# A decoder layer on eight cores: norm sums in column groups, x in smaller first pieces, two products of the chunk recurrence left out, another inverse root

### What is the reference?

```python
proj = x @ w_in                                   # q, k, v of both branches, z, beta, a, gates
o_att = dilated_window_attention(...)             # three head groups, merged by softmax sums
u = u0_ - einsum(wk_, s)                          # gated DeltaNet, chunk by chunk, s starts at 0
o = einsum(qd_, s) + einsum(attn_, u)
s = s * gl_ + einsum(kd_, u)
merged = gate[..., :D] * (o_att @ w_att_out) + gate[..., D:] * (o_dn @ w_dn_out)
h = LN1(alpha * x + merged @ w_o)
up = h @ w_up                                     # 1024 -> 2 x 2816
y = LN2(alpha * h + (gelu(dwconv3(a) + b) * gate) @ w_down)
```

### What does the change do?

The first tile of x comes in three column pieces, each with its own semaphore, and TensorE goes through them for both first units. The first chunk's state product is left out (the state is zero), its residual is the negated values, and the sample chunk's product with the identity is left out (its R is read where W was). The norm sums take four tiles at a time, each with 32 columns of `inv` into its own 32 output partitions of one bank; VectorE copies the bank to `quads`, and a product with `joins` (1/32) adds the four and spreads the sum. The inverse root is sqrt(v) times 1/v, corrected by 1.5 - 0.5 * sqrt(v)^2 / v, in place of 1/sqrt(v) with its correction. The up units go through eight banks. The diff, cut to its core:

```diff
 RAW = 6
-UP_BANKS = 6
+UP_BANKS = 8
...
         with ExitStack() as late:
-            inv = held(late, "inv", [P, P])
+            inv, joins, quads = held(late, "inv", [P, P]), held(late, "joins", [P, P]), held(late, "quads", [P, 4, LATE])
...
             var, root = held(late, "var", [P, LATE]), held(late, "root", [P, LATE])
+            spread_sq, spread = held(late, "spread_sq", [P, LATE]), held(late, "spread", [P, LATE])
...
             s = SEG0[FIRST["up"]]
-            return banks[(s % 2, 1 - s % 2, 3, 5, 6, 7)[i % UP_BANKS]]
+            return banks[(s % 2, 1 - s % 2, 3, 5, 6, 7, 2, 4)[i % UP_BANKS]]
+        def solved(n):
+            return sum(ch < CHUNKS for ch in ORDER[:n + 1])
...
             for n, (a, z) in enumerate(X_PIECES):
+                if n == 0:
+                    for i, (c0, w) in enumerate(WIDE):
+                        sp.dma_start(x[:, 0, c0:c0 + w], I["xT"][:, 0, c0:c0 + w]).then_inc(x0_in[i], 16)
+                        if i == 0:
+                            first_weights(1, 0)
+                    first_weights(0, 1)
+                    continue
                 sp.dma_start(x[:, a:z, :], I["xT"][:, a:z, :]).then_inc(x_in[n], 16)
-                if n == 0:
-                    first_weights(1, 0)
-                    first_weights(0, 1)
-                elif n == 1:
+                if n == 1:
...
+                for i, (c0, w) in enumerate(WIDE):
+                    pe.wait_ge(x0_in[i], 16)
+                    for u in range(2):
+                        if i == 0:
+                            first_weights_arrived(u, 0)
+                        nc.tensor.matmul(bank_of(3 * u + i)[:, 0:w], weights(u, 0), x[:, 0, c0:c0 + w], start=True, stop=False)
                 for k in range(KT):
+                    if k == 0:
+                        continue
...
+            def solution(ch):
+                return R if ch == CHUNKS else W
...
                 ch = ORDER[n]
+                if n == 0:
+                    return
...
                 ch = ORDER[n]
+                if ch == CHUNKS:
+                    return
...
                 for hh in range(DN_H):
-                    lhs = LT[:, ch * DN_H + hh, :] if ch < CHUNKS else ident
-                    ins = nc.tensor.matmul(banks[5][:, hh * P:(hh + 1) * P], lhs, R[:, hh, :], start=True, stop=True)
+                    ins = nc.tensor.matmul(banks[5][:, hh * P:(hh + 1) * P], LT[:, ch * DN_H + hh, :], R[:, hh, :], start=True,
+                                           stop=True)
...
             def state_update(n):
-                pe.wait_ge(w_ready, n + 1)
+                if ORDER[n] == CHUNKS:
+                    pe.wait_ge(r_ready, n + 1)
+                else:
+                    pe.wait_ge(w_ready, solved(n))
                 for hh in range(DN_H):
-                    ins = nc.tensor.matmul(banks[5][:, hh * P:(hh + 1) * P], Kd[:, n % 2, hh, :], W[:, hh, :], start=True,
+                    ins = nc.tensor.matmul(banks[5][:, hh * P:(hh + 1) * P], Kd[:, n % 2, hh, :], solution(ORDER[n])[:, hh, :], start=True,
...
-            def mean_product(ln, n, k):
-                pe.wait_ge(hp_ready, ln * KT + k + 1)
-                if ln == 0 and k == 0:
-                    pe.wait_ge(inv_ready, 1)
-                rest = ln == 1 and k >= CENTRE_TILES
-                last = KT - 1 if ln == 0 or rest else CENTRE_TILES - 1
-                ins = nc.tensor.matmul(banks[3 if rest else 2][:, 0:n], inv[:], hp[:, k, 0:n], start=k == (CENTRE_TILES if rest else 0),
-                                       stop=k == last)
-                if ln == 1 and k == CENTRE_TILES - 1:
-                    ins.then_inc(centre_summed, 1)
-                if k == KT - 1:
-                    ins.then_inc(mean_done, 1)
-            def variance_products(n):
-                for k in range(KT):
-                    if k % LN_TILES == 0:
-                        pe.wait_ge(ln_sq, k // LN_TILES + 1)
-                    ins = nc.tensor.matmul(banks[4][:, 0:n], inv[:], sq[:, k, 0:n], start=k == 0, stop=k == KT - 1)
-                ins.then_inc(var_done, 1)
-            def last_squares_summed(part):
-                pe.wait_ge(ln_sq, LN_PARTS + part + 1)
-                for k in range(*LAST_PARTS[part]):
-                    ins = nc.tensor.matmul(banks[4][:, 0:LATE], inv[:], sq[:, k, :], start=k == 0, stop=k == KT - 1)
-                if part == len(LAST_PARTS) - 1:
-                    ins.then_inc(var_done, 1)
+            def quad_sums(bank, src, ks, last):
+                for k in ks:
+                    q = k % 4
+                    ins = nc.tensor.matmul(banks[bank][block_of(q), 0:LATE], inv[:, 0:Q], src[:, k, :], start=k < 4, stop=k + 4 > last)
+                if ks[-1] == last:
+                    ins.then_inc(quads_summed, 1)
+            def quads_joined(bank, n, stop):
+                pe.wait_ge(quads_taken, n + 1)
+                return nc.tensor.matmul(banks[bank][:, 0:LATE], joins[:], quads[:, n, :], start=True, stop=stop)
+            def tile_sum(bank, src, k, start, stop):
+                return nc.tensor.matmul(banks[bank][:, 0:LATE], inv[:], src[:, k, :], start=start, stop=stop)
+            def first_mean_quads():
+                pe.wait_ge(inv_ready, 1)
+                pe.wait_ge(hp_ready, CENTRE_TILES)
+                quad_sums(2, hp, (0, 1, 2, 3), 5)
+                quad_sums(2, hp, (4, 5), 5)
+            def first_squares_summed():
+                for ks in ((0, 1, 2, 3), (4, 5, 6, 7)):
+                    pe.wait_ge(ln_sq, ks[-1] // LN_TILES + 1)
+                    quad_sums(4, sq, ks, KT - 1)
+            def centre_quads():
+                pe.wait_ge(hp_ready, KT + CENTRE_TILES)
+                quad_sums(2, hp, (0, 1, 2, 3), 5)
+                quad_sums(2, hp, (4, 5), 5)
+            def last_squares_summed():
+                for ks in ((0, 1, 2, 3), (4, 5, 6)):
+                    pe.wait_ge(ln_sq, LN_PARTS + (2 if ks[0] == 0 else 4))
+                    quad_sums(4, sq, ks, KT - 2)
...
                 ins.then_inc(seg_done, 1)
-                if f:
-                    mean_product(0, LATE, f - 1)
+                if f == KT - 2:
+                    first_mean_quads()
...
                     taken(pe, SEG0[u] - 2)
+                elif i == 6:
+                    pe.wait_ge(raw_taken, 1)
+                elif i == 7:
+                    pe.wait_ge(var_ready, 1)
...
                         pe.wait_ge(hg_ready, k + 1)
-                        if k == KT - 1:
-                            mean_product(0, LATE, KT - 1)
+                        if k == KT - 2:
+                            quads_joined(2, 0, False)
+                            tile_sum(2, hp, KT - 2, False, False)
+                        elif k == KT - 1:
+                            tile_sum(2, hp, KT - 1, False, True).then_inc(mean_done, 1)
...
+                    if i == 2 and k == 3:
+                        quads_joined(4, 1, True).then_inc(var_done, 1)
...
                 if i == 1:
-                    variance_products(LATE)
+                    first_squares_summed()
...
+                        if f == KT - 1 and k == 3:
+                            quads_joined(2, 2, True).then_inc(centre_summed, 1)
...
                     if f == KT - 1 and n == 0:
-                        mean_product(1, LATE, KT - 2)
+                        pe.wait_ge(hp_ready, 2 * KT - 1)
+                        tile_sum(3, hp, KT - 2, True, False)
                     elif f == KT - 1 and n == 1:
-                        for part in range(len(LAST_PARTS) - 1):
-                            last_squares_summed(part)
-                if 0 < f < KT - 1:
-                    mean_product(1, LATE, f - 1)
-            mean_product(1, LATE, KT - 1)
-            last_squares_summed(len(LAST_PARTS) - 1)
+                        last_squares_summed()
+                if f == KT - 2:
+                    centre_quads()
+            pe.wait_ge(hp_ready, 2 * KT)
+            tile_sum(3, hp, KT - 1, False, True).then_inc(mean_done, 1)
+            quads_joined(4, 3, False)
+            pe.wait_ge(ln_sq, LN_PARTS + len(LAST_PARTS))
+            tile_sum(4, sq, KT - 1, False, True).then_inc(var_done, 1)
...
             def values_taken(n):
-                act.wait_ge(w_done, n + 1)
+                if ORDER[n] == CHUNKS:
+                    return
+                act.wait_ge(w_done, solved(n))
...
+            rooted_so_far = [0]
+            def spread_taken():
+                nc.scalar.activation(spread[:], var[:], ACT.Sqrt).then_inc(rooted, 1)
+                act.wait_ge(rooted, rooted_so_far[0] + 1)
+                nc.scalar.activation(spread_sq[:], spread[:], ACT.Square).then_inc(rooted, 1)
+                rooted_so_far[0] += 2
...
                 act.wait_ge(var_ready, 1)
-                nc.scalar.activation(root[:, 0:n], var[:, 0:n], ACT.Sqrt).then_inc(rooted, 1)
+                spread_taken()
...
                 ch = ORDER[n]
```

(34 more changed lines are left out.)

### What did one profiled run look like?

How to read it: one execution, slowest core, us unless ns; L and a number is a source line. 1 busy time by engine, 2 the same in 40 slices (tenths; PEclk the granted TensorE clock), 3 DMA queues, 4 the chain that set the end, 5 groups by cost and what they waited for, 6 DMA issues and landing times.

```text
span 562.4 us, 11376 instructions; the slowest of 8 cores (554.6 to 562.4 us)
## 1 busy us (share of the span) xinstructions
PE 533.1 (95%) x4195; PEld 458.8 (82%) x4195; DVE 229.4 (41%) x655; ACT 120.6 (21%) x358; POOL 63.4 (11%) x79
## 2 busy tenths in 40 slices
PE   4999998999999999999999999999889999999993
PEld 2679666667779986677988888889789999999992
DVE  0035146646568730300155655653314753331014
ACT  1022222212213012202113221343112521111002
POOL 2001127646430000000100000000000000000001
PEclk9999999899999999999999999999999999999997
DMA  8831459433321147042597212137997888888961
GB/s 213 298 97 36 113 114 215 143 76 87 82 71 34 48 119 173 1 141 75 188 256 175 76 43 72 38 116 233 239 278 257 264 272 294 277 294 272 291 217 39
DMA packets 40294, 89.04 MB, mean 158 GB/s; under 512 B 15672, under 2 KB 20324, under 8 KB 39792
## 3 DMA queue, kind: packets, MB, share of 16 engines
q1 hardware_dynamic: 39488, 85.94, 51.6%
q0 software_dynamic: 752, 2.38, 1.8%
HBM read 83.36 MB, written 8.37 MB: 163 GB/s over the span
## 4 chain that ended last, share of the span: by engine, by line
PE 84%; DVE 6%; DMA 5%; issue 2%; ACT 1%; DVEq 0%; ACTq 0%; SPq 0%
PE bank L556 29%; PE bank L1019 9%; PE bank L549 8%; PE bank L1032 7%; PE bank L858 6%; PE bank L576 5%; DMA ring<-in_wu 4%; PE bank L996 3%; PE bank L743 2%; PE bank L641 1%; PE bank L727 1%; PE bank L988 1%; DMA x<-in_xT 1%; PE bank L749 1%; PE bank L697 1%
## 5 line engine op out<-in xcount | busy, mean ns | idle before, releaser
L556 PE MATMUL bank<-x,ring 128*128 128x343 f32 (+6 forms) x576 | 153.1, 421 | 2.1 <-DMA ring<-in_wu 2.1
L556 PEld LDWEIGHTS bank<-x,ring 128*128 128x128 f32 x576 | 101.4, 191 | 45.8 <-issue 5.3
L1019 PE MATMUL bank<-h,ring 128*128 128x131 f32 x608 | 69.0, 275 | 1.2 <-DMA ring<-in_wu 0.6
L1019 PEld LDWEIGHTS bank<-h,ring 128*128 128x128 f32 x608 | 68.6, 189 | 1.5 <-issue 1.5
L549 PE MATMUL bank<-ring,x 128*128 128x128 f32 (+1 forms) x400 | 46.5, 277 | 0.1
L549 PEld LDWEIGHTS bank<-ring,x 128*128 128x128 f32 x400 | 45.8, 191 | 0.9 <-issue 0.6
L858 PE MATMUL bank<-late_x,ring 128*128 128x131 f32 x320 | 42.7, 280 | 0.1
L1032 PE MATMUL bank<-hid,ring 128*128 128x131 f32 x352 | 41.1, 274 | 0.0
L1032 PEld LDWEIGHTS bank<-hid,ring 128*128 128x128 f32 x352 | 40.3, 189 | 0.0
L858 PEld LDWEIGHTS bank<-late_x,ring 128*128 128x128 f32 x320 | 38.1, 189 | 1.6 <-issue 0.2
L576 PE MATMUL bank<-x,ring 128*128 128x343 f32 x96 | 30.9, 486 | 7.3 <-DMA x<-in_xT 7.3
(11 more groups left out here) (288 smaller groups left out, 647.6 us busy)
## 6 DMA issues: line engine op xcount, KB each, us to landing
ring<-in_wu SPq DMA_DIRECT2D x115, 512.0 KB, 5.1
ring<-in_wu SPq DMA_DIRECT2D x16, 384.0 KB, 4.3
XF<-g_rows POOLq DMA_DIRECT2D x9, 256.0 KB, 4.8
x<-in_xT SPq DMA_DIRECT2D x4, 514.5 KB, 7.2
x<-in_xT SPq DMA_DIRECT2D x2, 1029.0 KB, 12.8
out_shift<-in_cache SPq DMA_DIRECT2D x2, 1022.0 KB, 12.1
inverted<-inverse SPq DMA_DIRECT2D x1, 1024.0 KB, 4.6
rows<-vals SPq DMA_DIRECT2D x1, 896.0 KB, 7.3
```

The costliest lines, as they stand in the source:

```text
L556: ins = nc.tensor.matmul(bank[:, 0:n], weights(u, k), src, start=k == 0, stop=k == KT - 1)
L1019: ins = nc.tensor.matmul(bank[:, 0:n], weights(u, k), src[:, k, :], start=k == 0, stop=k == KT - 1)
```

### What were the times without the change?

| | |
|---|---|
| time, median of 3 | 565.68 us |
| profiled execution: its time, span of its slowest core | 563.92 us, 562.4 us |
| spans of the cores | 554.6 to 562.4 us, granted clock 0.991 to 0.995 |
| TensorE matmul busy | 533.1 us (95%) |
| VectorE, ScalarE, GpSimd busy | 229.4, 120.6, 63.4 us |
| chain that ended last | TensorE 84%, VectorE 6%, DMA 5% |
| weight units of 512 KB | landed 5.1 us after issue (median of 115) |
| x pieces of 514.5 KB | landed 7.2 us after issue (median of 4) |
| data moved, first slice of 14 us | 213 GB/s |
| data moved, from the up stage to the slice before last | 257 to 294 GB/s a slice |

### Did it help?

New time over old: 0.9891, so faster.

The changed kernel takes 558.02 us (median of 5 runs, 556.18 to 579.55) beside 563.62 us of the kernel before (5 runs, 562.35 to 567.35): 0.9891 of it, 95% interval 0.9861 to 0.9922. Runs in which some cores show a lower granted clock and a span some per cent longer, as the one of 579.55 us, are left out of every ratio and every mean span here. On a second chip the same kernel gave 0.9892 (0.9865 to 0.9919).

A forecast was written before the change was run, and what follows sets the result against it. The prediction took TensorE as the bound, busy 533.1 of 562.4 us. Its gains summed to 7.9 us, less 1.0 for weight waits left 6.9, giving 558.8 us, within 556.0 to 562.8.

The forecast's parts named there:

- Recurrence: First and sample chunks: dropping the state product and a wait gives 1.9 us, dropping the sample's solve 0.6; 2.5 together.
- Norm sums: Norm stages: column groups run at the same time, two groups of four about 0.5 us, a join 0.23; 3.4 us saved.
- More up banks take away no wait that TensorE has today: Up stage: eight banks remove no present wait of TensorE, so no gain was counted for them.
- Inverse root: End of the kernel: the 0.98 us reciprocal starts with the variance, no longer after the square root; 0.6 us saved.
- Start: First matmul's wait for x: a third of the first 514 KB piece suffices, 1.6 us reckoned, 1.4 counted.
- 1.0 us given back as waits for weights: From the up stage on: saved matmul time can become waits for the weight ring; 1.0 us taken off the gain.

### Why was the prediction right, and which of its terms were not?

The main cause of the measured 1.1% is time taken off TensorE, which is the bound, in two places. Leaving out the first chunk's product with a zero state and the sample's product with the identity shortens the recurrence by 2.1 to 2.5 us on the mean of the eight cores (the mean core), alone or with the rest. The norm stages shorten by 2.7 us with the column-group sums and the eight banks alone. By itself the first measured 0.9956 of the time before and the second 0.9952; the whole change without the smaller first pieces of x measured 0.9892, and the whole change 0.9891 and, on another chip, 0.9892.

The forecast was 558.8 us, 6.9 us off the 565.68 us before; measured were 558.02 us. That the two times lie 0.8 us apart is in part luck: over five runs the kernel before takes 563.62 us, so the change is worth 5.6 us between the medians and 6.1 by the ratio, less than the 6.9 forecast. Term by term:

- **Recurrence, forecast 2.5 us: the total right, its two parts not.** Cores that do not wait for weights gain 2.5 to 2.6; waits give back up to 0.5 on the mean core. From the first chunk's turned values to its state update it was 8.41 us before and 6.71 after on the cores that do not wait, so the first chunk gave 1.7 and not 1.9. From the state update before the sample's to the sample's own it was 10.39 us and is 9.50 on every core, so the sample gave all of its solve's 0.89 and not 0.6: that VectorE sets the pace there was wrong. Two misses of opposite sign make the total right.
- **Norm sums, forecast 3.4 us: the term was mis-sized.** The rate of 0.05 us a product came from a row of products in column groups with 96 columns each, and the norms' have 131. The prediction's four sums work out to about 0.5 us each in the groups; they took 0.57, 0.72, 0.57 and 0.58. Left out altogether was the way back: the full-width products behind each of the four sums take 0.2 us more, 1.11 us and not 0.90 for eight instructions. Counted with both, in the chains, the first mean gives 0.4 us and not 0.6, its squares 0.7 and not 1.1, centre and last squares together 1.15 and not 1.7: 2.2 us. That the joins would not wait was right: no trace has a wait for their operand.
- **"More up banks take away no wait that TensorE has today": wrong.** The waits of the kernel before show 0.6 us for a bank that VectorE had not read yet, on all eight cores. With eight banks it is on none; with only the recurrence changed, and six banks, it is there on all eight. The new sums went with the eight banks in every run, so that the banks and not the sums took it away is argued and not shown. With the 2.2 us this makes 2.8, and 2.7 were measured. So one miss made up for half of the other.
- **Inverse root, forecast 0.6 us: half of it.** From variance to first use it went from 3.45 to 3.12 us. Only ScalarE's step left the chain; three VectorE operations follow the reciprocal in both, and the one of 0.60 us among them is in both. No run changes the root alone.
- **Start, forecast 1.4 us: right as far as the first stage, not shown in the total.** The first two units end 1.1 to 1.4 us earlier in every trace with the smaller first pieces of x. The way there was not the forecast one: the first product starts 1.8 to 2.3 us earlier on the mean core, more than the 1.6 reckoned, and part of it goes into TensorE's first instructions, of 0.57 us each where later ones of the same size take 0.29, and into waits for the next piece. Alone the pieces took the mean core's span down by 1.2 us. On top of the rest they show nothing: 5.8 us off the mean of the eight cores' spans without them, 6.1 with them. These two were taken on different chips, and the intervals of the ratios are 1.5 us wide to each side, so how much of the 1.2 us the whole change keeps stays open. The three parts alone, 0.9956, 0.9952 and 0.9947, would multiply to 0.986; the whole gave 0.9892.
- **1.0 us given back as waits for weights: of the right size, and not only where it was expected.** The terms as measured add up to 6.6 to 7.0 us, and the mean of the eight cores' spans fell by 6.1 on the second chip. Waits appear at single weight units: up to 0.5 us on the mean core in the recurrence, which the prediction did not name, and single waits of 0.3 to 1.5 us in the down stage of five cores in the first trace.

The theory formed on the first pair of traces, that the start's gain is lost at the ninth weight unit, did not hold. There the wait had grown from 1.2 to 2.3 us on the mean core, but with the pieces alone it was 1.5 and with the whole change on another chip 0.7. The stage that was 1.4 us longer in the first profile was 0.8 us shorter in the second.

### What carries over to other kernels?

When TensorE is the bound, ask of every product whether its operand is zero or the identity, and sum over channels in column groups, but price the return to the full array once for each sum. Here the return (0.2 us) and the join (0.23) stand against 0.78 us saved on six products and 1.09 on eight. Take a rate from products of the same width. Look through the waits for banks before saying that more banks bring nothing; a wait of 0.6 us on every core is a whole term here. A gain under half a per cent read from one profile's stage lengths needs a second profile before it gets a cause.

### What did the runs show of the hardware?

Behind some of the longer waits the granted clock fell. In the first trace after, core 0 stands idle for 2.96 us at 93 us, and the windows that follow (us; busy us of PE, PEld, DVE, ACT, POOL with instructions; granted clock, DMA share, GB/s) show

```profile
92.00:96.00 4.00, 1.03 (x10) 0.87 (x8) 2.08 (x5) 1.44 (x5) 2.99 (x5) 1.00 0.82 161
96.00:100.00 4.00, 4.00 (x8) 2.44 (x9) 2.81 (x6) 0.70 (x5) 4.00 (x5) 0.57 0.78 154
100.00:104.00 4.00, 4.00 (x20) 2.16 (x19) 3.25 (x15) 2.11 (x6) 3.37 (x5) 1.00 0.99 289
```

a granted clock of 0.57 for 4 us, most of it at 1.2 GHz, and the 16 instructions of the segment take 6.55 us, where they take 4.86 on cores whose clock stayed. The wait costs its own 3 us and 1.7 more. The same fell on five cores, after waits of 1.99 to 2.96 us; the other three kept 1.00 after waits of 1.34, 1.99 and 2.26. The kernel before has it on two cores, after 2.00 and 2.12 us.

The `TENSOR_TENSOR` in the inverse root, a VectorE operation of 128x131 with two operands in SBUF, took 0.60 us in norm 2, beside a running GpSimd operation, and 0.30 us in norm 1, where GpSimd was idle. The Trainium skill, SBUF — State Buffer, Who interferes with whom, says that VectorE with two SBUF inputs and a reading GpSimd operation exclude each other at a shared port. The trace agrees for `TENSOR_TENSOR`, slowed to 0.60 us; the `SCALAR_TENSOR_TENSOR` just ahead of it, also with two SBUF operands and beside GpSimd, took 0.30 us.

With the four copies of caches to outputs issued later, at 205 to 218 us, TensorE stopped for 5.3 to 7.2 us on seven cores among products with no wait between them. On each, a 16 KB packet of the instruction queue started 2.3 to 5.0 us into the stop, and TensorE went on 1.3 to 1.5 us after its end. That the late packet held TensorE fits these times and is not shown by a run.
